# Experts in unsplit fp32 on column tiles of TensorE (4x32 or 2x64 tokens), with seven one-MB weight blocks in the ring

**Profiler page.** How to read it: one execution, slowest core, us unless ns; L and a number is a source line. 1 busy time by engine, 2 the same in 40 slices (tenths; PEclk the granted TensorE clock), 3 DMA queues, 4 the chain that set the end, 5 groups by cost and what they waited for, 6 DMA issues and landing times.

```text
span 1752.2 us, 22524 instructions
## 1 busy us (share of the span) xinstructions
PE 1654.1 (94%) x9022; PEld 1374.8 (78%) x9022; DVE 1373.7 (78%) x1252; ACT 1031.1 (59%) x901; POOL 47.0 (3%) x44
## 2 busy tenths in 40 slices
PE   2999999988989999999799999999999999999996
PEld 2988678868869998897688777887778877788774
DVE  7886666675865545667898989989899898998888
ACT  2344444463334334434477888778887788877874
POOL 0000002000000000000100000000000000000010
PEclk9999999999989999999899999999999999999998
DMA  9688245704745646563599999999999999999994
GB/s 366 230 335 335 97 156 192 289 1 160 204 159 221 255 144 236 188 233 145 225 401 364 413 421 414 402 399 404 421 409 399 398 402 421 419 400 400 401 420 182
DMA packets 119663, 528.30 MB, mean 302 GB/s; under 512 B 10288, under 2 KB 16704, under 8 KB 76288
## 3 DMA queue, kind: packets, MB, share of 16 engines
q1 hardware_dynamic: 112704, 512.44, 75.2%
q10 hardware_dynamic: 5520, 9.62, 1.5%
q0 software_dynamic: 1328, 4.73, 0.7%
HBM read 519.84 MB, written 14.25 MB: 305 GB/s over the span
## 4 chain that ended last, share of the span: by engine, by line
PE 57%; DVE 11%; DMA 7%; ACT 3%; issue 1%; POOL 0%; SPq 0%; DVEq 0%; POOLq 0%; ACTq 0%
PE psum L937 15%; PE psum L939 15%; PE psum L938 15%; DVE units L2034 7%; DMA ring<-in_experts 7%; PE psum L1353 2%; PE psum L1354 2%; ACT units L1843 2%; PE psum L1264 1%; PE psum L1416 1%; PE psum L1375 1%; PE psum L1405 1%; DVE R L2434 0%; PE psum L1217 0%; PE psum L1468 0%
## 5 line engine op out<-in xcount | busy, mean ns | idle before, releaser
L2034 DVE TENSOR_TENSOR units<-ring,units 128x2048 fp32r<-128x2048 f32 (+1 forms) x439 | 990.6, 2280 | 224.2 <-ACT units L1571 133.8
L1843 ACT CAST units<-ring 128x2048 fp32r<-128x2048 f32 x320 | 609.4, 1914 | 177.2 <-PE psum L939 104.8
L1571 ACT CAST units<-ring 128x2048 fp32r<-128x2048 f32 (+1 forms) x119 | 218.6, 1880 | 215.8 <-PE psum L939 179.9
L937 PE MATMUL psum<-units,xr 128*128 128x512 f32 x672 | 267.9, 399 | 8.1 <-DVE units L2034 6.7
L939 PE MATMUL psum<-units,xr 128*128 128x512 f32 x672 | 263.2, 392 | 0.0
L938 PE MATMUL psum<-units,xr 128*128 128x512 f32 x672 | 263.0, 391 | 0.0
L937 PE MATMUL psum<-xr,units 128*128 128x256 f32 x864 | 248.7, 288 | 4.5 <-DVE xr L2034 3.2
L938 PE MATMUL psum<-xr,units 128*128 128x256 f32 x864 | 247.5, 286 | 0.0
L939 PE MATMUL psum<-xr,units 128*128 128x256 f32 x864 | 247.3, 286 | 0.0
L937 PE MATMUL psum<-units,H 128*128 128x512 f32 x472 | 185.6, 393 | 4.4 <-DVE H L2034 4.4
L938 PE MATMUL psum<-units,H 128*128 128x512 f32 x472 | 184.4, 391 | 0.0
(11 more groups left out here) (326 smaller groups left out, 1659.2 us busy)
## 6 DMA issues: line engine op xcount, KB each, us to landing
ring<-in_experts SPq DMA_DIRECT2D x336, 1024.0 KB, 11.3
ring<-in_mod_w SPq DMA_DIRECT2D x12, 2048.0 KB, 10.0
ring<-in_ret_w_in SPq DMA_DIRECT2D x11, 2048.0 KB, 10.1
ring<-in_fox_w_in SPq DMA_DIRECT2D x8, 2048.0 KB, 8.4
ring<-in_sc_w_in SPq DMA_DIRECT2D x6, 2048.0 KB, 8.1
ring<-in_ffn_w_gate SPq DMA_DIRECT2D x5, 2048.0 KB, 7.8
ring<-in_ffn_w_up SPq DMA_DIRECT2D x5, 2048.0 KB, 7.8
ring<-in_ffn_w_down SPq DMA_DIRECT2D x5, 2048.0 KB, 8.9
```

Source lines behind the costliest of these rows:

```text
L937: mm(dst, left[0], right[0], start=first, stop=False)
L1571: nc.scalar.copy(dst[0], src).then_inc(unit_high, 3 - len(parts))
L1843: nc.scalar.copy(dst, src).then_inc(unit_high, 1)
L2034: return v.tensor_tensor(dst, src, high.bitcast(F32), ALU.subtract)
```

**Starting point.**

| | us |
|---|---|
| median of 3 runs | 1754.8 (1753.14 to 1755.68) |
| span of the profiled execution | 1752.2 |
| TensorE busy | 1654.1 (94%) |
| VectorE busy | 1373.7 (78%) |
| ScalarE busy | 1031.1 (59%) |
| splitting of blocks by VectorE, 2.28 us each (whole program) | 990.6 |
| last products of the last expert begin at | 1737.3 |

**Reference program.**

```python
def moe_swiglu(x, w_router, w_gate, w_up, w_down):
    logits = (x @ w_router).astype(jnp.float32)
    top_val, top_idx = lax.top_k(logits, TOP_K)
    wts = jax.nn.softmax(top_val, axis=-1)
    gates = jnp.sum(jax.nn.one_hot(top_idx, N_EXPERTS, dtype=jnp.float32) * wts[..., None], axis=-2)
    out = jnp.zeros_like(x)
    for e in range(N_EXPERTS):
        h = jax.nn.silu(x @ w_gate[e]) * (x @ w_up[e])
        out = out + gates[..., e:e + 1].astype(x.dtype) * (h @ w_down[e])
    return out
...
        x = _layer_norm_2(DEEPNORM_ALPHA * x + ffn, ln_ffn_g[i], ln_ffn_b[i])
```

**Change tried.** The split of expert blocks, the units and the products in parts are gone. Each block is multiplied in fp32 straight from the ring, and becomes free when TensorE has used it. Experts at even places have 96 slots as three groups of 32: for each group, four matmuls with 32 stationary columns write four column tiles of one bank, each with another quarter of the block's columns. Experts at odd places have 64 slots and two column tiles of 64. Results are copied by ScalarE, turned in groups by TensorE, and gated behind the turn. The space of the former split units isn't used in the expert stage. The next expert's rows are loaded from GpSimd's queue, a spilled token is served in a second sweep with rooms of 96 in two parts for each expert, and the computation of places is moved ahead in VectorE's program.

```diff
...
+GATHER_AFTER = 20
...
+HELD = HALVES
+HELD_AGAIN = HELD
...
+WIDE = 2 * COLS
+SLABS = 4
+SLAB_END = (7, 15, 23, 27)
+DOWN_AT = SLAB_END[-1] + 1
+EH = DOWN_AT + EB // 2
+assert 3 * WIDE + COLS == EF and EH % HELD_AGAIN == 0
+FULL = (0, 2, 4, 6)
+GROUP = 32
+FROWS, LROWS = 3 * GROUP, 2 * GROUP
...
+def slab_groups(full, s):
+
+    return 3 if full else 2 if s < SLABS - 1 else 1
...
+        self.n, self.again, self.q = n, again, part if again else n % 2
+        self.full = again or n in FULL
+        self.room = FROWS if self.full else LROWS
...
+        spare = nc.alloc_sbuf_tensor_at("spare", [P, 2 * UNITS, ROWS * D // 2], F32, offset=units_at)
...
+        e_x = [X[:, q * KB * FROWS:(q + 1) * KB * FROWS].rearrange("p (k t) -> p k t", k=KB) for q in range(2)]
+        hidden = region(0, EB, FROWS)
+        e_c = region(2688, 3, COLS)
+        e_s = region(4224, 2, 256)
+        y_sb = region(4736, 3 * 256)
...
+        def held_at(s):
+
+            if s >= HALVES:
+                return spare[:, s - HALVES, :]
+            return ring[:, 2 * RING if s == 0 else (2 * LOADED + s - 1) % (2 * RING), :]
+
+        def held(at, h):
+
+            if at.again:
+                s = h % HELD_AGAIN
+                fills = len(range(s, NE * EH, HELD)) + h // HELD_AGAIN + 1
+                return s, 16 * fills + at.n * (16 * EH // HELD_AGAIN)
+            g = at.halves + h
+            return g % HELD, 16 * (g // HELD + 1)
...
+            def expert(e):
+
+                of = 0
+                if e > 0:
                     sp.wait_ge(order_ready, 1)
                     of = sp.value_load(order[0:1, e:e + 1], min_val=0, max_val=NE - 1)
                 for h in range(EH):
-                    if h == ROWS_BEFORE and more:
-                        load_rows_of(e + 1, 1 - q)
-                    before, at = (e, h - HALVES) if h >= HALVES or number == 1 else (e - 1, h - HALVES + EH)
-                    if whole(before, at):
-                        sp.wait_ge(expert_used, before * EH + at + 1)
-                    elif number == 0 and before < 0:
-                        sp.wait_ge(unit_ready, 2 * PRE + h - HALVES + 1)
-                    else:
-                        sp.wait_ge(unit_ready, 2 * PRE + made(before, at) + 1)
+                    g = e * EH + h
+                    s = g % HELD
+                    if g >= HELD:
+                        sp.wait_ge(expert_used, g - HELD + 1)
+                    elif g >= HALVES:
+                        sp.wait_ge(*released(2 * PRE - UNITS + (g - HALVES) // 2))
+                    elif g > 0:
+                        sp.wait_ge(unit_ready, 2 * PRE - HALVES + g + 1)
                     src = t["experts"][bass.ds(of, 1), h, :, :].rearrange("o p n -> (o p) n")
-                    sp.dma_start(ring[:, expert_slot(h), :], src).then_inc(half_filled[expert_slot(h)], 16)
-
-            sweeps(sp, expert, lambda: load_rows_of(NE, 0), after=lambda: sp.wait_ge(x_ready, 6 * NT))
+                    sp.dma_start(held_at(s), src).then_inc(half_filled[s], 16)
...
-            def expert_unit(e, q, h, view):
-                if whole(e, h):
-                    pe.wait_ge(*expert_filled(e, h))
-                    return [view(ring[:, expert_slot(h), :])]
-                pe.wait_ge(unit_ready, 2 * PRE + made(e, h) + 1)
-                return [view(units[:, expert_unit_at(e, q, h), i, :]) for i in range(2)]
...
-            def light_product(dst, left, right, first, last):
-
-                mm(dst, left, right[0], start=first, stop=False)
-                return mm(dst, left, right[1], start=False, stop=last)
...
+            def half_of(at, h, parts=1):
+
+                s, count = held(at, h)
+                pe.wait_ge(half_filled[s], count)
+                return held_at(s).rearrange("p (r n) -> p r n", r=parts)
...
+            def first_gather():
+
+                pe.wait_ge(sel_ready, 1)
+                for i in range(2):
+                    for j in range(KB // 2):
+                        k = i * KB // 2 + j
+                        for tt in range(NT):
+                            last = mm(psum[:, 6 + i, j * FROWS:(j + 1) * FROWS], x[:, tt, k * P:(k + 1) * P],
+                                      e_sel[:, tt, 0:FROWS], start=(tt == 0), stop=(tt == NT - 1))
+                    last.then_inc(turn_filled, 1)
...
+            def wait_acc(at, s):
+
+                if s >= 2:
+                    pe.wait_ge(copied, at.groups + at.group(s - 1, 0))
+                elif at.follows and s == 0:
+                    pe.wait_ge(copied, at.groups)
+                elif at.follows:
+                    pe.wait_ge(y_copied, at.experts)
...
+            def across(at, s, left, right, first, last):
+
+                if at.full:
+                    width = right.shape[-1] // 4
+                    for b in range(3):
+                        for j in range(4):
+                            out_at = psum[j * GROUP:(j + 1) * GROUP, acc_bank(at, s, b), 0:width]
+                            made = mm(out_at, left[:, b * GROUP:(b + 1) * GROUP], right[:, j * width:(j + 1) * width],
+                                      start=first, stop=last)
+                    return made
+                chunks = right.shape[-1] // WIDE
+                for c in range(chunks):
+                    for j in range(2):
+                        w = (j * chunks + c) * COLS
+                        made = mm(psum[j * LROWS:(j + 1) * LROWS, acc_bank(at, s, c), :], left[:, 0:LROWS],
+                                  right[:, w:w + COLS], start=first, stop=last)
+                return made
...
+            def turn_group(at, s, i):
+
+                local = at.turn(s, i)
+                pe.wait_ge(copied, at.groups + at.group(s, i) + 1)
+                pe.wait_ge(turn_emptied, at.turns + local - 1)
+                b = turn_bank(at, local)
+                blocks = 2 if at.full and s == SLABS - 1 else 4
+                for j in range(blocks):
+                    last = nc.tensor.transpose(b[:, j * P:(j + 1) * P], e_c[:, i, j * P:(j + 1) * P], ident)
+                last.then_inc(turn_filled, 1)
...
+            def expert(at):
+
+                for s in range(SLABS):
+                    wait_acc(at, s)
+                    narrow = s == SLABS - 1
+                    for i in range(KB // 2 if narrow else KB):
+                        h = s * KB + i
+                        w = half_of(at, h, 2 if narrow else 1)
+                        for r in range(2 if narrow else 1):
+                            k = 2 * i + r if narrow else i
+                            if s == 0 and k % 4 == 0:
+                                inputs_ready(at, k // 4)
+                            last = across(at, s, e_x[at.q][:, k, :], w[:, r, :], k == 0, k == KB - 1)
+                        last.then_inc(expert_used, 1)
+                        after(at, h)
+                wait_acc(at, SLABS)
                 for k in range(EB):
-                    h = 4 * PAIRS + k // 2
+                    h = DOWN_AT + k // 2
+                    if k % KB == 0:
+                        s = k // KB
+                        i = slab_groups(at.full, s) - 1
+                        pe.wait_ge(turn_emptied, at.turns + at.turn(s, i) + 1)
                     if k % 2 == 0:
-                        w = expert_unit(e, q, h, lambda a: as_rows(a, 2))
...
+                        w = half_of(at, h, 2)
+                    last = across(at, SLABS, hidden[:, k, :], w[:, k % 2, :], k == 0, k == EB - 1)
                     if k % 2 == 1:
                         last.then_inc(expert_used, 1)
+                        after(at, h)
...
+            def scatter():
+
+                pe.wait_ge(copied, GROUPS_AT[NE])
+                pe.wait_ge(turn_emptied, TURNS_AT[NE])
+                pe.wait_ge(y_copied, NE)
+                pe.wait_ge(y_high, 1)
+                for tt in range(NT):
+                    for c in range(2):
+                        rows_at = slice(c * LROWS, (c + 1) * LROWS)
+                        mm(psum[:, SCATTER_BANKS[2 * tt + c], :], e_selT[rows_at, tt * P:(tt + 1) * P], y_sb[rows_at, 0:COLS],
+                           start=True, stop=True).then_inc(scatter_filled, 1)
...
-            def high(e, q, h):
-
-                if h < EH and whole(e, h):
-                    return
-                act.wait_ge(*expert_filled(e, h))
-                last_in = SPLIT[made(e, h) - UNITS] if isinstance(e, int) and e < NE else e * EH + h - UNITS
-                act.wait_ge(expert_used, last_in + 1)
-                dst, src = expert_unit_parts(e, q, h, 0)
-                nc.scalar.copy(dst, src).then_inc(unit_high, 1)
...
+            def expert(at):
+
+                for s in range(SLABS):
+                    act.wait_ge(expert_used, at.halves + SLAB_END[s] + 1)
+                    width = 256 if at.full and s == SLABS - 1 else COLS
+                    for i in range(slab_groups(at.full, s)):
```

(213 more changed lines are left out.)

663 lines of the change are left out of this document (158 added, 505 removed).

**Effect.** New time over old: 0.9922, so faster.

The changed kernel took 1741.7 us (1738.2 to 1742.4, four runs) where the kernel before took 1754.1 us: ratio 0.9922, 95% interval 0.9908 to 0.9936, 12 us faster. The forecast of 1712 us had put it 42 us faster.

What follows compares the result with a forecast made beforehand. In the expert stage TensorE and the weight stream lie close together, with 421 GB/s as the stream's ceiling. Start 845 + four pairs 848 + tail 17 gives 1710 us in the profile, 1712 timed; range 1688 to 1742.

Steps and rivals of the forecast that it cites:

- a start of the experts at 845 us: Before the expert stage: unsplit blocks need no splits or casting, so products start near 845 us, when first rows are ready.
- the middle term: Expert stage: four pairs of a large and a small expert at 212 us each, about 848 us.
- Products on column tiles: Expert stage, TensorE: twelve 512-column products cost 2.67 us, two tiles 1.8; large expert 119 us, small about 82.
- The stream's time for a pair: Expert stage, weight loads: a pair's 88.1 MB at a ceiling of 421 GB/s takes 209 us.
- The carry of the ring: Change from large to small expert: seven-block ring carries about five blocks, so a small expert takes some 93 us.
- The stall at the start: Old expert start: rows ready at 845 us, casting back in rhythm only at 865; the change removes this stall.
- The tail: After the expert stage: last return and norm take 17 us.
- The feared second sweep: Large rooms shrink from 128 to 96; one expert with more tokens starts 16 parts of about 115 us, 3550 in all.

**Why the prediction had the direction and missed the size.**

The forecast summed a start of the experts at 845 us, 848 us for the stage and 17 for the tail, 1710 in the profile. The changed kernel's profile has 847.7 + 875.7 + 17.1. Of the miss of some 30 us, 28 lie in the middle term. That term was four times 212 us, the time forecast for a pair, a large expert (96 slots) and the small one (64 slots) behind it; the pairs took 217.8, 218.4, 218.2 and 221.3 us. This is the step that failed, and it failed in two of its numbers: the time that the weight stream needs for a pair, 209 us where it is 216, and the landed blocks that pass from a large to a small expert, five where it is about 2.5.

**Main cause of the measured outcome.** TensorE bound the old large experts from end to end, 121.1 us each; there the change brought 3.1 us on average for three of them and 7.8 us for the first. The small experts stayed at 100 us (98.9 to 99.7 before for the same places). There TensorE had been busy nearly throughout before (98.8 us of a window of 100); now it works faster but waits for the weight stream, in which a block lands every 2.485 us: 13.8 us of idle time in each of the first three. A large and a small expert together took 220 us before in the steady middle of the stage and 218.3 us after, and 216 us is all that the stream can do. Two opposite edits show it: with twice the ring blocks, later pairs took 216.2 to 217.6 us; with a third of the large experts' multiplications left out (one run), 215.7 and 215.3 us. So of TensorE's savings only 2 to 4 us for a steady pair could be had with these transfers. ScalarE and VectorE were relieved of 630 and 754 us of busy time, but they did not bound these pairs.

The last pair fell by 7.1 us. In the old last small expert TensorE waited 6.5 us for VectorE's splits; that this is where the gain came from is likely, but no run tested it.

**Products on column tiles: right.** Twelve fp32 products of a large block were set at 2.67 us, from the overlap that a convolution earlier in the program showed, and took 2.60; a large expert was set at 119 us and took 118. A small block was set at 1.8 us of TensorE and took 1.74 (nine blocks in 15.64 us).

**The stream's time for a pair: too small by 7 us.** The forecast divided 88.1 MB by the best rate of the profile, 421 GB/s, and got 209 us. The rate was right for the weights (208.7 us at a block each 2.485 us), but the same DMA engines carry other rows. In the kernel with fourteen ring blocks a pair took 216.5 us. With the loads of the next expert's rows cut away as well it fell to 213.2 us, with the stores of results cut away instead to 215.3 us. Loads thus cost 3.3 us and stores some 1.2, which leaves about 3 us of surplus. Some 0.9 us of it may be the fetching of instructions: over a pair of the changed kernel the two instruction queues moved 0.27 MB in 0.4% of the DMA engines' time. No run took that away, and the rest stays unexplained. The Trainium skill, page "DMA: Bandwidth & Descriptors", section "Measured (HBM→SBUF, 128 partitions, SWDGE, issued from GpSimd)", gives 425 GB/s for a 16 MB load by one core alone through GpSimd's queue; the 421 of the trace, in blocks of one MB issued by SyncE, lies close. The Trainium skill, the same page, section "Issuing engines are not separate DMA queues", says that DMAs started by different engines run on the same 16 DMA engines and interleave; the trace agrees in that the pair got shorter when GpSimd's loads or ScalarE's stores were cut away.

**The carry of the ring: too large.** The forecast let five landed blocks pass from a large to the next small expert. The issues of loads in the late part of a large expert show why it was less: 7.0 us passed from issue to landing, so at one release each 2.7 us some 2.6 of the seven blocks are always in flight, and one is in use; 3.4 are left. In the trace 3 or 4 blocks had landed when a small expert began, and it kept TensorE's pace for 11 blocks in 21 us, in which 8.5 landed: 2.5 came from the carry. The dose agrees: six blocks in the ring lengthened each small expert by 2.2 to 3.8 us, and with ten or more, later pairs fell to the stream's 216 to 217 us. More room alone does not give the five either: with ten or fourteen blocks 4 or 5 had landed when a later small expert began, as the large one gives the stream no more time to get ahead. The two errors overlap and do not add: with 2.5 blocks of carry and everything else as forecast, a pair comes to 119 + 98 = 217 us (an estimate: 104.4 us for 42 blocks less 2.5 x 2.485); with the stream's true time alone, to 216. So with the stream as it is, the short ring costs a steady pair only about 2 us.

The other effect of a deep ring was not in the forecast at all: filled before the experts begin, fourteen blocks shortened the first pair by 17 us (217.8 to 200.7), which is seven blocks' landing time of 17.4 us; that is two thirds of the 25 us which that ring gained.

**The stall at the start: 20 us forecast, 5.0 real.** The forecast read the stall from ScalarE's timeline, where casting came back to its rhythm 20 us after the first rows were ready. TensorE had four split blocks to work on meanwhile, 11 us of products, and stood idle only from 855.3 to 860.3 us. The stall is no term of the forecast's sum, so the misreading did not move the 1712 us; it made the old stage look 20 us dearer at its start and cheaper behind it (872 us, where it took 893.7 with the stall). The first large expert fell from 125.5 to 117.7 us. That it began 3.6 us later is not the change's doing as far as the runs show, since in the six edited kernels, with nearly the same program ahead of the experts, it began between 841.8 and 848.7 us.

**The tail: right in size.** 17 us were forecast, without a working, and 17.1 measured, 2.7 us longer than before. The feared second sweep over the experts did not run: 336 blocks were loaded.

**What to carry to other kernels.**

Before pricing a saving on one engine, work out what the stream needs for the whole period, with every transfer that shares the DMA engines, and subtract it from the present time: that difference, here 4 us in 220, is the most that a steady period can save, however much the engine's own work shrinks. A stage whose periods alternate between compute-bound and stream-bound needs room in the ring for the blocks in flight and the one in use besides those that it is to carry over; here ten blocks were enough and seven too few. A ring's first filling can be worth more than its steady effect. Read a start-up stall on the engine that bounds the stage, not on the one that feeds it.

**What the runs showed of the hardware.**

Four column tiles of 32 overlapped completely in fp32. An untiled 64-column block took 3.58 us for four products of 512 columns, 0.895 us each; on four tiles twelve took 2.60 us, 0.217 us each, 4.1 times as fast, and on two tiles four took 1.74 us, 2.06 times. The Trainium skill, page "TensorE: Matmul & The Clock Gate", section "Measured speedup vs the span model", gives a speedup of 2.38 for three column tiles at 512 columns, that is 0.79 for each tile. No run here has three tiles; with four and with two the measured speedup is 1.03 for each tile, and for this kernel the measurement decides. The clock was granted in full in every window of the stage that is shown.

A load of 0.26 MB of rows through GpSimd's queue lowered the rate of all queues together to 380 and 390 GB/s in two windows of five microseconds, where it was 419 and 424 without the load; taking such loads away gave 3.3 us for a pair, of which their bytes are only 1.6 (0.65 MB at 421 GB/s).
